# End stage of a diffusion backbone step: expert rows gated and added on TensorE, three parked tiles normalized on GpSimd

**Profile.** How to read it: one execution, slowest core, us unless ns; L and a number is a source line. 1 busy time by engine, 2 the same in 40 slices (tenths; PEclk the granted TensorE clock), 3 DMA queues, 4 the chain that set the end, 5 groups by cost and what they waited for, 6 DMA issues and landing times. The chain is left out here.

```text
span 2073.2 us, 39355 instructions
## 1 busy us (share of the span) xinstructions
PE 1908.4 (92%) x14555; PEld 1548.7 (75%) x14556; DVE 1124.6 (54%) x1761; ACT 751.4 (36%) x1287; POOL 411.1 (20%) x316
## 2 busy tenths in 40 slices
PE   6899999999999999999999988999999998899990
PEld 3888888888875488887888766777776777677780
DVE  3566777677674734232222276854457557454338
ACT  2523442443331122221322112744456447443332
POOL 0254334434431222121121334000000000000004
PEclk7899999999999999999999999999999999999995
DMA  8143234233326342353223506966569569654354
GB/s 297 31 147 104 83 116 136 90 98 126 118 81 208 109 142 79 92 151 107 89 92 104 181 13 238 319 213 194 175 210 316 191 200 331 214 176 164 101 173 167
DMA packets 186860, 320.06 MB, mean 154 GB/s; under 512 B 26137, under 2 KB 77729, under 8 KB 186619
## 3 DMA queue, kind: packets, MB, share of 16 engines
q1 hardware_dynamic: 170683, 286.00, 42.0%
q10 hardware_dynamic: 12192, 17.00, 2.4%
q0 software_dynamic: 3744, 13.63, 1.8%
HBM read 283.89 MB, written 32.67 MB: 153 GB/s over the span
## 5 line engine op out<-in xcount | busy, mean ns | idle before, releaser
L1964 ACT ACTIVATE whi<-wring 128x1024 fp32r<-128x1024 f32 (+1 forms) x324 | 314.8, 979 | 407.6 <-PE pp L1270 353.9
L1268 PE MATMUL pp<-whi,xTh 128*128 128x512 f32 (+1 forms) x1152 | 443.8, 385 | 20.0 <-issue 11.1
L1270 PE MATMUL pp<-wlo,xTh 128*128 128x512 f32 (+1 forms) x1152 | 430.7, 374 | 0.0
L1269 PE MATMUL pp<-whi,xTl 128*128 128x512 f32 (+1 forms) x1152 | 430.6, 374 | 0.0
L2627 DVE TENSOR_TENSOR wlo<-wring,whi 128x1024 fp32r<-128x1024 f32 (+1 forms) x180 | 209.5, 1164 | 267.5 <-ACT whi L1964 217.9
L1268 PEld LDWEIGHTS pp<-whi,xTh 128*128 128x128 f32 x1152 | 217.9, 189 | 69.5 <-issue 26.2
L1270 PEld LDWEIGHTS pp<-wlo,xTh 128*128 128x128 f32 x1152 | 218.0, 189 | 38.8
L1269 PEld LDWEIGHTS pp<-whi,xTl 128*128 128x128 f32 x1152 | 218.4, 190 | 34.4
L1268 PE MATMUL pp<-whi,hTh 128*128 128x512 f32 x528 | 212.6, 403 | 7.6 <-DVE hTl L2649 2.4
L1270 PE MATMUL pp<-wlo,hTh 128*128 128x512 f32 x528 | 207.1, 392 | 0.0
L1269 PE MATMUL pp<-whi,hTl 128*128 128x512 f32 x528 | 206.6, 391 | 0.0
(11 more groups left out here) (322 smaller groups left out, 3071.6 us busy)
## 6 DMA issues: line engine op xcount, KB each, us to landing
wring<-in_moe_w_gu SPq DMA_DIRECT2D x320, 256.0 KB, 3.7
wring<-in_ada_w SPq DMA_DIRECT2D x80, 512.0 KB, 4.8
wring<-in_moe_w_down SPq DMA_DIRECT2D x160, 256.0 KB, 3.6
wring<-in_ffn_w_gu SPq DMA_DIRECT2D x80, 256.0 KB, 3.0
wring<-in_dn_w_in SPq DMA_DIRECT2D x128, 128.0 KB, 2.6
wring<-in_ffn_w_down SPq DMA_DIRECT2D x40, 256.0 KB, 3.0
expert_in<-zeros SPq DMA_DIRECT2D x36, 256.0 KB, 3.3
wring<-in_ada_w SPq DMA_DIRECT2D x32, 256.0 KB, 5.3
```

The lines of the kernel that those rows point to most:

```text
L1268: pe.matmul(out, hi[:, c0 + c, tt], wh, start=(first and c == 0), stop=False)
L1269: pe.matmul(out, lo[:, c0 + c, tt], wh, start=False, stop=False)
L1270: mm = pe.matmul(out, hi[:, c0 + c, tt], wl, start=False, stop=(last and c == nk - 1))
L1964: act.activation(whi[:, hs, 0:nk, 0:w], wring[:, ring_v.slot(k), 2 * s:2 * s + nk, 0:w], ACT.Copy)\
```

**Old kernel.**

| what | value |
|---|---|
| time before, median of 3 runs | 2086.44 us (2085.21 to 2088.66) |
| the profiled execution's own time | 2075.06 us |
| its span | 2073.2 us |
| PE busy (matmul) | 1908.4 us, 92% |
| DVE (VectorE) busy | 1124.6 us, 54% |
| ACT (ScalarE) busy | 751.4 us, 36% |
| POOL (GpSimd) busy | 411.1 us, 20% |
| mean granted TensorE clock | 0.971 |

**Task.**

```python
def moe_swiglu(h, router_w, w_gu, w_down):
    probs = jax.nn.softmax((h @ router_w).astype(jnp.float32), axis=-1)
    top_p, top_i = lax.top_k(probs, TOP_K)
    top_p = top_p / jnp.sum(top_p, axis=-1, keepdims=True)
    gates = jnp.sum(jax.nn.one_hot(top_i, N_EXPERTS, dtype=jnp.float32) * top_p[..., None],
                    axis=-2).astype(h.dtype)
    y = jnp.zeros_like(h)
    for e in range(N_EXPERTS):
        y = y + gates[..., e:e + 1] * swiglu(h, w_gu[e], w_down[e])
    return y

# in run_trunk, for each sub-layer
        x = layer_norm(ALPHA * x + g2 * y, p['ln_g'][i, 1], p['ln_b'][i, 1])
```

**Modification.** TensorE, after its last expert, multiplies two diagonal 128x128 gate matrices with the two gathered rows of a tile and accumulates both in PSUM, in 32-bit float. ScalarE writes the ten diagonal matrices into hbuf. VectorE reads the sum from PSUM. GpSimd normalizes x of tiles 4, 3 and 2 in three operations each, ahead of its wait for the expert rows; VectorE keeps tiles 0 and 1. A semaphore for the strict mask near the start is dropped.

```diff
@@ -379,13 +379,13 @@
             slot_free modcol_ready xt_ps xt_ready xh_ready xl_ready z_ready gate_step gate_act q_k_v_ps conv_in conv_step
             silu_done tok_ps sq_done v_ready ss_ps chunk_high chunk_low_dve chunk_low_pool wm_step ss_done rn_step qkn head_ps qkT_ready
             gram_ps gram_sb gm_ready decay_ps ex_ready a_step w_step inv_init inv_swapped off_ready vt_ps vt_sb
-            upd_x_ps upd_y_ps inv_upd kdec_ready mask_ready rhs_ready solve_ps s_read_ps s_add_ps vn_ready o_upd z_side
+            upd_x_ps upd_y_ps inv_upd kdec_ready rhs_ready solve_ps s_read_ps s_add_ps vn_ready o_upd z_side
             s_upd sp_ready state_in state_out sqo_done sso_done rno_step og_step ogT_ps oT_ready res_ps res_step
             ln_step ln_rstd poolT_ps poolT_sb pool_ps route_step route_act final_out pool_const
             xt_upper xs_zero slot_hi hrow_ready xs_scattered x_parked x_back hcol_ps hcol_ready tbl_ready y_in
             end_rows end_act end_res end_out g1_in ln0_rows_in g2_in ln0_in h_tiles 
             ln0_x ffn_res ksum raw_in combo_step mid_rows_in gs_in pool_bias_in h2_rows_in
-            a2_in pw_scaled x2_step """.split()
+            a2_in pw_scaled x2_step x2_pool """.split()
         S = {n: sem(n) for n in names}
         slot_loaded = [[sem(f"slot_loaded{i}_{half}") for half in ("first", "second")] for i in range(RING)]
         ada_in = [sem(f"ada_in{i}") for i in range(RING)]
@@ -465,13 +465,7 @@
 
             return eng.value_load(tbl[0:1, 0, bass.ds(e + 1, 1)], min_val=1, max_val=T)
 
-        def end_scaled(t):
-
-            return t + 1 if t < 2 else 2 * t
-
-        def end_squared(t):
-
-            return 2 * t + 3 if t < T - 1 else 2 * T
+        gate_diag = hbuf.rearrange("p t n -> p (t n)").rearrange("p (t i n) -> p t i n", t=T, i=2)
 
         def next_expert(eng, rn, rc, n, n2):
 
@@ -872,7 +866,6 @@
             def decay(h, i):
 
                 if h == 0 and i == 0:
-                    pe.wait_ge(S["mask_ready"], 2)
                     pe.wait_ge(S["gate_act"], 6)
                 pe.wait_ge(S["gm_ready"], 4 * h + 2 * i + 2)
                 if i:
@@ -1460,6 +1453,16 @@
             pe.matmul(bank(5)[:, 40:80], cmat(ONES), rt[:, 10, :, :], start=True, stop=True).then_inc(S["once_ps"], 1)
             keep_clock(3)
             ffn(1)
+            for t in range(T):
+                pe.wait_ge(S["end_act"], 2 * t + 2)
+                pe.wait_ge(yg_in[t], 32)
+                if t >= 4:
+                    pe.wait_ge(S["end_res"], 2 * (t - 4) + 1)
+                for a in range(2):
+                    part = slice(512 * a, 512 * a + 512)
+                    pe.matmul(PP[t % 4][:, part], gate_diag[:, t, 0, :], yA[:, t, part], start=True, stop=False)
+                    mm = pe.matmul(PP[t % 4][:, part], gate_diag[:, t, 1, :], yB[:, t, part], start=False, stop=True)
+                mm.then_inc(S["res_ps"], 1)
 
 
         @block.gpsimd
@@ -1640,6 +1643,15 @@
                 for i in range(2):
                     pool.indirect_dma_start(xs_dram[:, :], bass.IndirectOffsetOnAxis(ap=pos[:, i, t:t + 1].bitcast(U32), axis=0),
                                             hrow[:, t, :], None).then_inc(S["xs_scattered"], 16)
+            pool.wait_ge(S["a2_in"], 32)
+            pool.wait_ge(S["x_back"], 16)
+            for i, t in enumerate((4, 3, 2)):
+                xt = x[:, t, :].rearrange("p (a n) -> p a n", a=2)
+                pool.tensor_scalar(xt, xt, lnmv[:, t, 0:1], rstd[:, 1, t:t + 1], ALU.subtract, ALU.mult).then_inc(S["x2_pool"], 1)
+                pool.wait_ge(S["x2_pool"], 3 * i + 1)
+                pool.tensor_tensor(xt, xt, norm_row(0), ALU.mult).then_inc(S["x2_pool"], 1)
+                pool.wait_ge(S["x2_pool"], 3 * i + 2)
+                pool.tensor_tensor(xt, xt, norm_row(1), ALU.add).then_inc(S["x2_pool"], 1)
             total = pool.value_load(tbl[0:1, 1, 8:9], min_val=8, max_val=SLOTS - 1)
             ahead = total * 2 + 3
             pool.wait_ge(F[1]["xTl_ready"], ahead)
@@ -1652,7 +1664,7 @@
                                             bass.IndirectOffsetOnAxis(ap=pos[:, i, t:t + 1].bitcast(U32), axis=0))\
                         .then_inc(yg_in[t], 16)
             for t in range(T):
-                pool.wait_ge(S["end_act"], end_squared(t))
+                pool.wait_ge(S["end_act"], 2 * T + t + 1)
                 pool.tensor_scalar(rstd[:, 0, t:t + 1], lnst[:, t, 1, 0:1], 1.0 / D, EPS, ALU.mult, ALU.add).then_inc(S["ln_rstd"], 1)
                 pool.wait_ge(S["ln_rstd"], 6 * T + 2 * t + 1)
                 pool.tensor_tensor(rstd[:, 1, t:t + 1], rstd[:, 0, t:t + 1], mhalf[:, 0:1], ALU.pow).then_inc(S["ln_rstd"], 1)
@@ -1720,7 +1732,7 @@
             chunk_high(1)
             act.wait_ge(S["consts_in"], 32)
             for i, m in enumerate((LT, GT)):
-                act.activation(strict_mask[:, i, :], cmat(m), ACT.Copy).then_inc(S["mask_ready"], 1)
+                act.activation(strict_mask[:, i, :], cmat(m), ACT.Copy)
 
             act.wait_ge(S["gate_step"], 3)
             act.activation(gates5[:, SPA, :, :], gates5[:, SPA, :, :], ACT.Exp, scale=-1.0).then_inc(S["gate_act"], 1)
@@ -2142,15 +2154,16 @@
             def square_sum(t):
 
                 act.wait_ge(S["ln_step"], 9 * T + t + 1)
+                act.wait_ge(S["end_res"], 2 * t + 2)
                 act.activation(yA[:, t, :], x[:, t, :], ACT.Square, bias=lnmv[:, t, 1:2], accum_out=lnst[:, t, 1, 0:1])\
                     .then_inc(S["end_act"], 1)
 
+            act.wait_ge(S["route_step"], ROUTE_PICK + 4)
             for t in range(T):
-                act.wait_ge(yg_in[t], 32)
-                act.activation(yA[:, t, :], yA[:, t, :], ACT.Copy, scale=gates2[:, 0, t:t + 1]).then_inc(S["end_act"], 1)
-                if t:
-                    square_sum(t - 1)
-            square_sum(T - 1)
+                for i in range(2):
+                    act.activation(gate_diag[:, t, i, :], ident, ACT.Copy, scale=gates2[:, i, t:t + 1]).then_inc(S["end_act"], 1)
+            for t in range(T):
+                square_sum(t)
 
 
         @block.vector
@@ -2910,6 +2923,7 @@
             rsync()
             for i, m in enumerate((m1, m2)):
                 rts(dve.tensor_tensor(gates2[:, i, :], m.rearrange("p t o -> p (t o)"), rt[:, SUM, :, 4], ALU.mult))
+            assert step[0] == ROUTE_PICK + 4
             ffn(1)
 
             def folded(ap):
@@ -2917,7 +2931,7 @@
 
             dve.wait_ge(S["a2_in"], 32)
             dve.wait_ge(S["x_back"], 16)
-            for t in range(T):
+            for t in range(2):
                 xt = folded(x[:, t, :])
                 dve.scalar_tensor_tensor(xt, xt, lnmv[:, t, 0:1], norm_row(0), ALU.subtract, ALU.mult).then_inc(S["x2_step"], 1)
                 dve.wait_ge(S["x2_step"], 2 * T + 2 * t + 1)
@@ -2926,16 +2940,16 @@
             def end_residual(t):
 
                 y, xt = yA[:, t, :], x[:, t, :]
-                dve.wait_ge(S["end_act"], end_scaled(t))
-                dve.scalar_tensor_tensor(y, yB[:, t, :], gates2[:, 1, t:t + 1], y, ALU.mult, ALU.add).then_inc(S["end_res"], 1)
-                dve.wait_ge(S["end_res"], 3 * t + 1)
+                dve.wait_ge(S["res_ps"], 2 * T + t + 1)
                 if t == 0:
                     dve.wait_ge(S["end_rows"], 64)
-                    dve.wait_ge(S["x2_step"], 4 * T)
-                dve.tensor_tensor(folded(y), folded(y), end_row(1 if t else 0), ALU.mult).then_inc(S["end_res"], 1)
-                dve.wait_ge(S["end_res"], 3 * t + 2)
+                    dve.wait_ge(S["x2_step"], 2 * T + 4)
+                dve.tensor_tensor(folded(y), folded(PP[t % 4][:, :]), end_row(1 if t else 0), ALU.mult).then_inc(S["end_res"], 1)
+                dve.wait_ge(S["end_res"], 2 * t + 1)
+                if t >= 2:
+                    dve.wait_ge(S["x2_pool"], 3 * (T - t))
                 dve.scalar_tensor_tensor(xt, xt, 1.0, y, ALU.mult, ALU.add, accum_out=lnst[:, t, 0, 0:1]).then_inc(S["end_res"], 1)
-                dve.wait_ge(S["end_res"], 3 * t + 3)
+                dve.wait_ge(S["end_res"], 2 * t + 2)
                 dve.tensor_scalar(lnmv[:, t, 1:2], lnst[:, t, 0, 0:1], -1.0 / D, None, ALU.mult).then_inc(S["ln_step"], 1)
 
             def end_norm(t):
```

**Predicted.** The end was taken as bound by a chain: store of the last expert rows, GpSimd's gather, VectorE's five tiles. Terms -5.1, +1.2, +3.3 and +5 us summed to +4.4 us, giving 2091 us, range 2085 to 2100.

**Effect.** Change in run time: +0.65%.

The kernel with the change takes 2098.51 us (median, 2094.87 to 2106.66), the kernel before 2086.44 us in the same comparison. The ratio is 1.0065 with a 95% interval of 1.0052 to 1.0078: slower by 10.8 to 16.3 us.

The account below looks back on a forecast made before the run.

Parts of the forecast that it names:

- TensorE's sum: First tile at the end: four float matmuls, about 5.8 us, replace ScalarE's scaling and VectorE's sum, 2.5 us: +3.3 us.
- What bounds the end: Kernel's end: last expert rows stored, GpSimd gathers them, then VectorE works five tiles in turn, some 6.4 us each.
- x normalizations taken off VectorE: Six of ten leave VectorE; they ran while it waited for the gather, so they give nothing.
- Delay of the gather: GpSimd normalizes three tiles of 6.7 us ahead of its gathers; first gather near 2034 instead of 2029.01: +5 us.
- the subtract and multiply: Part of each x tile GpSimd normalizes ahead of its gathers: estimated at 1.5 us.
- The products and sums: GpSimd's 128x1024 operations in each x tile ahead of the gathers: 2.41 us for a product, 0.2 us per hand-over.
- the register load: On GpSimd between its three tiles, ending near 2032, and the first gather, starting near 2034.
- A later tile: TensorE's sum for tiles after the first: 5.2 us or less each, keeping up with VectorE.
- The fear that the clock would stay low: TensorE at the end: clock stays at 0.50, matmuls take 6.8 us a tile and pace the end, near 2100 us.
- VectorE's saving: Gated sum off VectorE leaves about 5.15 us per tile; four of five tiles lie behind the first's start: -5.1 us.
- the first root: Shorter pair of residuals at the head of VectorE's end shows more of the wait for it: +1.2 us.
- The opposite case: GpSimd's passes at 1.8 us, done by 2029, gather not held up; TensorE's clock recovers, costing only 1.5 us: 2083 us.

**Why the prediction was right in direction and wrong in size.**

**The main cause.** GpSimd's three tiles stand in its queue ahead of the gathers that start the whole end. They end long after the expert rows are there, and the first gather starts 13.8 us later than before (16.7 instead of 2.9 us behind the issue of the last store of expert rows). With GpSimd's three tiles alone added to the kernel before, and its gated sum kept on VectorE, the kernel took 2098.71 us against 2085.06 before, ratio 1.0055; with TensorE's sum alone, and no tile on GpSimd, it took 2083.68 us, ratio 0.9985.

**What bounds the end: right.** The prediction had the chain store, gather, VectorE tile by tile, and said that x normalizations taken off VectorE give nothing because they ran while it waited. With one tile moved to GpSimd, where it fitted ahead of the gather, the kernel took 2084.39 us, against 2083.68 with none moved: no gain from it.

**Delay of the gather: right mechanism, mis-sized term.** This is the step that failed. The forecast was +5 us, from three tiles of 6.7 us done near 2032; measured was +13.8 us, and the three tiles took 30.6 us (2028.83 to 2059.38). The main error was the subtract and multiply with two per-partition scalars (TENSOR_SCALAR on 128x1024), for which no row stood and 1.5 us was estimated. It took 3.80, 5.84 and 3.77 us, 13.4 us instead of 4.5. The products and sums, 2.41 us by the forecast, took 2.34 us in the third tile, where VectorE did nothing, but up to 3.27 us elsewhere, 16.7 us for six where 14.5 were forecast. On the other side, 2 us were set down for the register load between the passes and the gather; that gap was 0.15 us.

By the Trainium skill, GPSIMD Engine Reference, section 3.1, a two-input elementwise operation costs about 2.6 cycles an element at 1.2 GHz; an estimate from it is 2.2 us for 1024 elements. The trace has 2.34 us undisturbed, 5% more, and so bears it out. The Trainium skill, GPSIMD Engine Reference, section 4.1, calls one-input operations roughly line rate. The TENSOR_SCALAR of this kernel, with one tile as input and two scalars per partition, is slower at 3.77 us than the two-input one, so here the measurement decides.

**Contention: not in the forecast, and smaller.** With both engines at work VectorE's 1.28 us operation took 3.25 us and GpSimd's 3.8 us one 5.84 us. With VectorE's two tiles held until GpSimd was done, the first gather came 2.8 us sooner, and the kernel still took 2096.33 us, ratio 1.0052. An undisturbed tile is 8.6 us (3.77 + 2.34 + 2.34 and the gaps), so three would take 25.8 us and overrun even without contention: some 14 us lie between the landing of x and the issue of the last store, and 2.9 more to the gather. By these numbers about 9 of the 13.8 us come from the undisturbed lengths and 4.7 us (30.6 less 25.8, before rounding) from contention, an estimate; the run with VectorE's two tiles held back removed 2.8 of them.

The Trainium skill, GPSIMD Engine Reference, section 8, says that GpSimd shares its SBUF interfaces with VectorE and contends with VectorE instructions that have two SBUF inputs. The trace agrees for most of them: weight splits of two inputs, 1.23 us when GpSimd is idle, took up to 2.74 us beside it. But one kept 1.22 us within a TENSOR_SCALAR of GpSimd.

**TensorE's sum: right, set a little too high.** The forecast for the first tile was 5.8 us in place of 2.5 us for ScalarE's scaling and VectorE's sum, +3.3 us. Measured was 5.2 us of matmuls, 5.4 us from the landing of its rows (about 2066.0) to VectorE's first reading at 2071.36, and +2.8 us from the first gather to that reading (11.8 us, before 9.1 us). Its clock stood at 0.50 (1.2 GHz) after 27.7 us of idling, and from the third product on one started every 0.86 us at a clock of 1.00 (2.4 GHz). A later tile took 3.4 us, where up to 5.2 us was set down. The fear that the clock would stay low and pace the end at 6.8 us a tile did not come true.

**VectorE's saving: right, a little better.** The forecast was -5.1 us for four tiles and +1.2 us for the first root, together -3.9 us. From the first gate-row product to the end it was 35.1 us before (from 2038.09) and 30.3 us after (from 2071.36), -4.8 us. The wait for the root did not show: the root was ready at 2076.4, ahead of VectorE's first normalization at 2077.39. Instead VectorE waited 0.75 us for the second tile's matmuls.

**The sum.** +13.8 for the gather, +2.8 for the first tile's sum, -4.8 on VectorE: +11.8 us, which is what the profile has to rounding (58.8 against 47.1 us) and inside the timed 10.8 to 16.3 us. The forecast had +5, +3.3 and -3.9, +4.4 us in all and 2091 us; the measured 2098.5 us lay near the upper end of its range of 2085 to 2100. That it lay within the range is luck: the 2100 us were set for a clock that stays low, which did not happen. The opposite case, GpSimd's passes at 1.8 us each, had no row for its pass length: its products never took under 2.34 us. By the forecast's own terms (-3.9 and +1.5 us) it comes to 2084 us and not to the 2083 it named.

**What to carry to other kernels.**

Work given to an idle engine is free only up to the moment at which that engine's queue holds something of the chain. Here the slot from the landing of x to the gather was about 17 us: one tile of 9.6 us fitted, three, 30.6 us together, did not. Before moving work ahead of such an instruction, sum its operations from rows of the same form on that engine, and where there is no row (here a TENSOR_SCALAR on GpSimd) measure one alone or widen the range to the slow side.

**What the runs showed of the hardware that was not expected.**

- On GpSimd a TENSOR_SCALAR with two per-partition scalars on 128x1024 32-bit floats took 3.77 us with VectorE idle, 1.6 times the 2.34 us of a TENSOR_TENSOR of that size.
- GpSimd and VectorE slow each other. A VectorE operation of two SBUF tiles went from 1.23 us to as much as 2.74, one of tile, scalar and tile from 1.28 to 3.25 us (3.36 us with GpSimd's tiles alone). But not each pair suffers: the timeline after has an operation of 1.28 us within a TENSOR_SCALAR of GpSimd, and another that a TENSOR_TENSOR of GpSimd joined on its way.

The timeline of VectorE after, during GpSimd's first two tiles:

```profile
2033.48 2.74 DVE L2649 TENSOR_TENSOR wlo<-wring,whi 128x1024 fp32r<-128x1024 f32 x1 [2.38 <-ACT whi L2001]
...
2039.59 1.22 DVE L2649 TENSOR_TENSOR wlo<-wring,whi 128x1024 fp32r<-128x1024 f32 x1
2040.73 2.06 DVE L2936 SCALAR_TENSOR_TENSOR x<-x,lnmv,norm_rows 128x1024 f32<-128x1024 f32 x1
2042.82 1.28 DVE L2938 SCALAR_TENSOR_TENSOR x<-x,rstd,norm_rows 128x1024 f32<-128x1024 f32 x1
2044.02 1.28 DVE L2936 SCALAR_TENSOR_TENSOR x<-x,lnmv,norm_rows 128x1024 f32<-128x1024 f32 x1
2045.34 3.25 DVE L2938 SCALAR_TENSOR_TENSOR x<-x,rstd,norm_rows 128x1024 f32<-128x1024 f32 x1
```

GpSimd meanwhile worked TENSOR_TENSORs from 2032.72 to 2035.14 and from 2035.21 to 2038.48, the TENSOR_SCALAR of its second tile from 2038.46 to 2044.30, and two more TENSOR_TENSORs from 2044.39 to 2047.50 and from 2047.58 to 2050.78.

Beside the TENSOR_TENSORs the rows fit turns, in which the operation that starts later waits for the other to end:

- VectorE's operation of 2044.02 was under way when GpSimd's product started at 2044.39. It kept its 1.28 us, and the product took 3.11 instead of 2.34 us.
- VectorE's next one started at 2045.34, within that product. It ended at 2048.59, 1.1 us after the product.
- GpSimd's next product started at 2047.58, within that operation, and ended 2.2 us after it. The split of 2033.48 and the product of 2035.21 follow one another in the same way.

Each later one ends about its own undisturbed length after the earlier one. The TENSOR_SCALAR does not fit so simply: within its 5.84 us (3.77 us undisturbed) VectorE's operations of 2039.59 and 2042.82 kept their 1.22 and 1.28 us, while the one of 2040.73 took 2.06 us. The turns are read from these rows; no run tested them.
